# Conformer layer of an eight-core encoder: the norm in half blocks, the gate products on GpSimd, the statistics in six slices

**Trace summary.** One profiled execution on the slowest core, in us unless ns is written; L12 is line 12 of the kernel. 1 busy time (PEld: TensorE's weight loads), 2 busy tenths in 40 slices (PEclk: granted clock), 3 DMA queues, 4 the chain that ended last, 5 costly groups with the idle time before them and its releaser, 6 DMA issues.

```text
span 2308.9 us, 36374 instructions; the slowest of 8 cores (2287.0 to 2308.9 us)
## 1 busy us (share of the span) xinstructions
PE 2077.5 (90%) x12543; PEld 1083.4 (47%) x12543; DVE 1221.2 (53%) x1956; ACT 788.3 (34%) x1357; POOL 255.2 (11%) x431
## 2 busy tenths in 40 slices
PE   2996999999899999999989498888677998999998
PEld 1432555554455555555444255544333454555544
DVE  1464553223466666665244267765486245786534
ACT  4561233323511111111463133334344345444322
POOL 2233201100101111100002000000110001111000
PEclk9998999999999999999999799998898999999999
DMA  9500926734753333333335878887333347334324
GB/s 192 133 20 9 142 33 127 105 73 136 134 114 56 56 56 56 56 47 53 112 110 95 141 132 146 150 144 124 61 63 93 112 125 122 61 61 61 79 83 151
DMA packets 184322, 220.83 MB, mean 96 GB/s; under 512 B 84720, under 2 KB 104304, under 8 KB 183536
## 3 DMA queue, kind: packets, MB, share of 16 engines
q0 software_dynamic: 55008, 102.00, 29.7%
q1 hardware_dynamic: 129136, 116.51, 20.2%
HBM read 266.99 MB, written 53.43 MB: 139 GB/s over the span
## 4 chain that ended last, share of the span: by engine, by line
PE 73%; DMA 8%; DVE 7%; ACT 4%; issue 4%; SPq 2%; POOL 1%; DVEq 0%; ACTq 0%; POOLq 0%
PE ps L385 35%; PE ps L428 19%; PE ps L520 6%; PE ps L594 5%; PE ps L464 4%; DMA big<-gbuf 3%; PE ps L533 2%; DMA big<-xt 2%; DMA big<-w_ada 2%; SPq L1426 2%; DVE big L1201 2%; DVE big L1203 1%; ACT big L806 1%; PE ps L408 1%; ACT big L662 1%
## 5 line engine op out<-in xcount | busy, mean ns | idle before, releaser
L385 PE MATMUL ps<-big 128*128 128x512 bf16 (+4 forms) x5248 | 845.4, 317 | 56.9 <-DMA big<-w_ada 27.0
L385 PEld LDWEIGHTS ps<-big 128*128 128x128 bf16 x5248 | 431.9, 98 | 437.8 <-issue 62.7
L428 PE MATMUL ps<-big 128*128 128x512 bf16 (+5 forms) x2560 | 490.0, 345 | 5.2 <-DVE big L1169 5.2
L520 PE MATMUL ps<-big 128*128 128x492 bf16 (+1 forms) x1920 | 374.9, 356 | 41.4 <-ACT big L797 25.2
L428 PEld LDWEIGHTS ps<-big 128*128 128x128 bf16 x2560 | 239.6, 98 | 233.5 <-issue 9.3
L520 PEld LDWEIGHTS ps<-big 128*128 128x128 bf16 x1920 | 180.3, 101 | 220.7 <-issue 72.8
L939 DVE SCALAR_TENSOR_TENSOR big<-ps,big 128x512 f32<-128x512 f32 (+4 forms) x192 | 108.9, 581 | 326.1 <-PE ps L428 307.7
L630 ACT ACTIVATE big<-big 128x512 bf16<-128x512 f32 (+4 forms) x200 | 109.3, 556 | 352.8 <-DVE big L939 326.0
L464 PE MATMUL ps<-big 128*128 128x512 bf16 (+1 forms) x576 | 131.3, 388 | 19.9 <-DMA big<-w_v 13.4
L761 ACT ACTIVATE big<-ps 128x512 bf16<-128x512 f32 (+2 forms) x80 | 42.0, 525 | 288.8 <-PE ps L385 288.7
L662 ACT ACTIVATE big<-big 128x512 bf16<-128x512 f32 (+3 forms) x192 | 137.2, 752 | 9.8 <-DVE big L902 6.0
(11 more groups left out here) (127 smaller groups left out, 1712.2 us busy)
## 6 DMA issues: line engine op xcount, KB each, us to landing
big<-w_ada POOLq DMA_DIRECT2D x96, 256.0 KB, 8.6
xbuf<-big SPq DMA_DIRECT2D x72, 256.0 KB, 2.0
big<-xbuf SPq DMA_DIRECT2D x72, 256.0 KB, 3.1
big<-w_in_b POOLq DMA_DIRECT2D x64, 256.0 KB, 9.6
big<-w_in_c POOLq DMA_DIRECT2D x48, 256.0 KB, 8.2
gbuf<-big SPq DMA_DIRECT2D x16, 548.0 KB, 8.7
big<-gbuf SPq DMA_DIRECT2D x128, 68.5 KB, 5.1
ybuf<-big SPq DMA_DIRECT2D x16, 540.0 KB, 3.9
```

Source lines behind the costliest of these rows:

```text
L385: ins = pe.matmul(out, lhsT=lhs(k), rhs=rhs(k), start=(k == 0), stop=(k == n - 1))
L428: ins = pe.matmul(bank(b)[:, 0:w if l != 2 or t < LT else 192], lhsT=w8[e // 8][:, e % 8, :], rhs=rhs, start=(k == 0), stop=(k == 15))
L520: ins = pe.matmul(bank(b)[:, 0:w], lhsT=w8[:, k, :], rhs=HT[:, k, o:o + w], start=(k == 0), stop=(k == 7))
```

**Timings so far.**

- time, three runs: 2302.39, 2306.01, 2533.93 us; median 2306.01
- the profiled execution: time 2310.43 us; span of its slowest core 2308.9 us
- spans of the eight cores: 2287.0 to 2308.9 us
- PE, DVE, ACT, POOL busy: 90%, 53%, 34%, 11% of the span
- chain that ended last: PE 73%, DMA 8%, DVE 7%, ACT 4%
- layer three's gate half: about 1590 to 1781 us; output projection from 1781 us
- PE, DVE, ACT, POOL busy, 1700 to 1740 us: 28.03, 33.08, 19.18, 6.37 of 40 us

**Task.**

```python
# layer 2 of 4: Conformer convolution module, E = 2048 channels
a, ag, z = jnp.split(jnp.einsum('bsd,de->bse', h, w_in_c), 3, axis=-1)
glu = a * jax.nn.sigmoid(ag)
ext, conv_c_new = with_history(glu, hist_c, CCONV_W - 1)
y = causal_depthwise_conv(ext, w_conv_c) + b_conv_c      # 31 taps
y = jax.nn.silu(layer_norm(y, ln_c_g, ln_c_b))           # over all 2048 channels
out = jnp.einsum('bse,ed->bsd', y * jax.nn.silu(z), w_out_c)
x = x + gate * out
```

**Modification.** The norm of a block is done in two halves of 1080 columns, with `LT_` freed by halves. The gate products go from DVE to GpSimd, which now runs them between its weight loads. The statistics go in six slices of 360 columns; the squares of block 15 are not added to `S2` by DVE but summed by TensorE straight from the bf16 squares, the squares of the mean go from DVE to ScalarE, and the statistics' matmuls stand ahead of z block 4 instead of behind its second tile. The roots (Ln, Exp) go by halves and stand before z tile 24 instead of 28.

```diff
-LN_AT = 30
+LN_AT = 28
+HALF = [slice(0, 1080), slice(1080, 2160)]
+SLICE = [slice(360 * i, 360 * i + 360) for i in range(6)]
 def pe_stats(pe):
+    cv_sum.wait_ge(pe, (14, 1))
+    for i, o in enumerate(SLICE):
+        cv_sum.wait_ge(pe, (15, i // 3))
+        b = claim(pe, ("st", 0, i), st_dve, "mu%d" % i)
+        pe.matmul(bank(b)[:, 0:360], lhsT=onesf, rhs=S1[:, o], start=True, stop=True)...
+        b = claim(pe, ("st", 1, i), st_dve, "var%d" % i)
+        pe.matmul(bank(b)[:, 0:360], lhsT=onesf, rhs=S2[:, o], start=True, stop=False)
+        cv_sq.wait_ge(pe, (15, i // 3))
+        pe.matmul(bank(b)[:, 0:360], lhsT=onesb, rhs=SQC[:, o], start=False, stop=True)...
 def pe_c(pe):
-                if c == 4 and t == 1:
-                    pe_stats(pe)
+            if c == 3:
+                pe_stats(pe)
 def act_conv_sq(act, c):                      # block 15 by halves
+    for h, o in enumerate(HALF):
+        act.activation(out=SQC[:, o], in_=YS[:, c, o], func=AF.Square, ...)
 def act_z(act, c, t):
             elif c == 4:
-                cv_sum.wait_ge(act, (15, 1))
+                st_mm.wait_ge(act, (1, 5))
-def act_ln(act, c):
-    ln_x.wait_ge(act, (c, 1))
-    act.activation(out=YS[:, c, 0:YW], in_=LT_, func=AF.Silu, ...)
+def act_ln(act, c, h):
+    o = HALF[h]
+    ln_x.wait_ge(act, (c, h, 1))
+    act.activation(out=YS[:, c, o], in_=LT_[:, o], func=AF.Silu, ...)
+def act_mean_sq(act):
+    for i, o in enumerate(SLICE):
+        st_dve.wait_ge(act, "mu%d" % i)
+        act.activation(out=LT_[:, o], in_=MU[:, o], func=AF.Square)...
+def act_root(act, h):                         # Ln, then Exp, of RS[:, HALF[h]] after "max%d" % h
 def act_c(act):
-                if 5 * c + t == LN_AT - 2:    # Ln and Exp of the whole RS
-                if 5 * c + t == LN_AT + 3 * k and k < 16:
-                    act_ln(act, k)
-                    k += 1
+                if (c, t) == (4, 0):
+                    act_mean_sq(act)
+                if (c, t) == (4, 4):
+                    for h in range(2):
+                        act_root(act, h)
+                for h in range(2):
+                    k = (5 * c + t - LN_AT - 2 * h) // 3
+                    if 0 <= k < 16 and 5 * c + t == LN_AT + 3 * k + 2 * h:
+                        act_ln(act, k, h)
                 act_z(act, c, t)
 def dve_conv_sums(dve, c):                    # block 15: S1 alone, by halves
 def dve_stats(dve):                           # by halves: three means, three variances, one max
-def dve_gate_mul(dve, c):
-    ln_act.wait_ge(dve, c)
-    cz_act.wait_ge(dve, (c, LT))
-    dve.tensor_tensor(out=YS[:, c, 0:YW], in0=YS[:, c, 0:YW], in1=ZS[c % 6], op=ALU.mult)...
 def dve_c(dve):
         for c in range(16):
+            for h, o in enumerate(HALF):
+                if c > 0:
+                    ln_act.wait_ge(dve, (c - 1, h))
+                dve.scalar_tensor_tensor(out=LT_[:, o], in0=YS[:, c, o], scalar=pv_("bcC")[:, c:c + 1], in1=MU[:, o], ...)
+                st_act.wait_ge(dve, "rs%d" % h)
+                ln_x.wait_ge(dve, (c, h, 0))
+                dve.tensor_tensor(out=LT_[:, o], in0=LT_[:, o], in1=RS[:, o], op=ALU.mult)...
-            if c >= 1:
-                dve_gate_mul(dve, c - 1)
-        dve_gate_mul(dve, 15)
+def pool_gates(pool, i):
+    for c in range(16):
+        while i < len(plan) and not waits_for(i, c + 4):
+            pool_fetch(pool, i, i + 1)
+            i += 1
+        ln_act.wait_ge(pool, (c, 1))
+        cz_act.wait_ge(pool, (c, LT))
+        pool.tensor_tensor(out=YS[:, c, 0:YW], in0=YS[:, c, 0:YW], in1=ZS[c % 6], op=ALU.mult)...
+    return i
+def waits_for(i, c):
+    start, n = plan[i][2:4]
+    for s in range(start - NS, start - NS + n):
+        _, _, _, _, sg, ev = plan[taker[s]]
+        if sg is o_mm and ev[0] == 2 or sg is cz_mm and ev[0] > c or sg is ada_mm and ev[0] == 3 and ev[1] // 2 + 2 > c:
+            return True
+    return False
 def pool_program(pool):
+    # weight loads in order up to z block 1's, then:
+    pool_fetch(pool, pool_gates(pool, z_at + 2), len(plan))
```

More of the change, by code:

```diff
@@ L537, in pe_stats @@
     def pe_stats(pe):
[L538 to L542, removed]
+        cv_sum.wait_ge(pe, (14, 1))
+        for i, o in enumerate(SLICE):
+            cv_sum.wait_ge(pe, (15, i // 3))
+            b = claim(pe, ("st", 0, i), st_dve, "mu%d" % i)
+            pe.matmul(bank(b)[:, 0:360], lhsT=onesf, rhs=S1[:, o], start=True, stop=True).then_inc(*st_mm.inc((0, i)))
+            b = claim(pe, ("st", 1, i), st_dve, "var%d" % i)
+            pe.matmul(bank(b)[:, 0:360], lhsT=onesf, rhs=S2[:, o], start=True, stop=False)
+            cv_sq.wait_ge(pe, (15, i // 3))
+            pe.matmul(bank(b)[:, 0:360], lhsT=onesb, rhs=SQC[:, o], start=False, stop=True).then_inc(*st_mm.inc((1, i)))
     def pe_c(pe):
@@ L773, in act_conv_sq @@
             cv_sum.wait_ge(act, (c - 1, 1))
-        act.activation(out=SQC, in_=YS[:, c, 0:YW], func=AF.Square, bias=pv_("bcC")[:, c:c + 1]).then_inc(*cv_sq.inc(c))
+        if c < 15:
+            act.activation(out=SQC, in_=YS[:, c, 0:YW], func=AF.Square, bias=pv_("bcC")[:, c:c + 1]).then_inc(*cv_sq.inc(c))
+            return
+        for h, o in enumerate(HALF):
+            act.activation(out=SQC[:, o], in_=YS[:, c, o], func=AF.Square, bias=pv_("bcC")[:, c:c + 1]).then_inc(*cv_sq.inc((c, h)))
     def act_z(act, c, t):
@@ L802, in act_z @@
                            func=AF.Silu).then_inc(*cz_act.inc((c, t)))
-    def act_ln(act, c):
-        ln_x.wait_ge(act, (c, 1))
-        act.activation(out=YS[:, c, 0:YW], in_=LT_, func=AF.Silu, scale=pv_("gC")[:, c:c + 1], bias=pv_("bC")[:, c:c + 1]).then_inc(*ln_act.inc(c))
+    def act_ln(act, c, h):
+        o = HALF[h]
+        ln_x.wait_ge(act, (c, h, 1))
+        act.activation(out=YS[:, c, o], in_=LT_[:, o], func=AF.Silu, scale=pv_("gC")[:, c:c + 1], bias=pv_("bC")[:, c:c + 1]).then_inc(*ln_act.inc((c, h)))
+    def act_mean_sq(act):
+        for i, o in enumerate(SLICE):
+            st_dve.wait_ge(act, "mu%d" % i)
+            act.activation(out=LT_[:, o], in_=MU[:, o], func=AF.Square).then_inc(*st_act.inc("mu2%d" % i))
+    def act_root(act, h):
+        o = HALF[h]
+        st_dve.wait_ge(act, "max%d" % h)
+        act.activation(out=RS[:, o], in_=RS[:, o], func=AF.Ln, bias=EPS).then_inc(*st_act.inc("ln%d" % h))
+        st_act.wait_ge(act, "ln%d" % h)
+        act.activation(out=RS[:, o], in_=RS[:, o], func=AF.Exp, scale=-0.5).then_inc(*st_act.inc("rs%d" % h))
     def act_c(act):
@@ L822, in act_c @@
                     act_conv_sq(act, c - 3)
-        k = 0
         for c in range(16):
             for t in range(NT):
-                if 5 * c + t == LN_AT - 2:
[L827 to L832, removed]
-                if 5 * c + t == LN_AT + 3 * k and k < 16:
-                    act_ln(act, k)
-                    k += 1
+                if (c, t) == (4, 0):
[7 more added lines that the diff above has]
+                        act_ln(act, k, h)
                 act_z(act, c, t)
@@ L1113, in dve_conv_sums @@
         Y = YS[:, c, 0:YW]
-        if c == 0:
+        if c == 15:
+            cv_sum.wait_ge(dve, (14, 1))
+            for h, o in enumerate(HALF):
+                dve.scalar_tensor_tensor(out=S1[:, o], in0=Y[:, o], scalar=bc, in1=S1[:, o], op0=ALU.add, op1=ALU.add).then_inc(*cv_sum.inc((c, h)))
+        elif c == 0:
             dve.tensor_scalar_add(out=S1, in0=Y, scalar1=bc).then_inc(*cv_sum.inc((c, 0)))
@@ L1152, in dve_stats @@
     def dve_stats(dve):
[L1153 to L1164, removed]
-    def dve_gate_mul(dve, c):
-        ln_act.wait_ge(dve, c)
-        cz_act.wait_ge(dve, (c, LT))
-        dve.tensor_tensor(out=YS[:, c, 0:YW], in0=YS[:, c, 0:YW], in1=ZS[c % 6], op=ALU.mult).then_inc(*c_gate.inc(c))
+        for h in range(2):
+            for i in range(3 * h, 3 * h + 3):
+                st_mm.wait_ge(dve, (0, i))
+                dve.tensor_scalar_mul(out=MU[:, SLICE[i]], in0=bank(bank_of["st", 0, i])[:, 0:360], scalar1=1.0 / E).then_inc(*st_dve.inc("mu%d" % i))
+            for i in range(3 * h, 3 * h + 3):
+                st_act.wait_ge(dve, "mu2%d" % i)
+                st_mm.wait_ge(dve, (1, i))
+                dve.scalar_tensor_tensor(out=RS[:, SLICE[i]], in0=bank(bank_of["st", 1, i])[:, 0:360], scalar=1.0 / E, in1=LT_[:, SLICE[i]],
+                                         op0=ALU.mult, op1=ALU.subtract).then_inc(*st_dve.inc("var%d" % i))
+            st_dve.wait_ge(dve, "var%d" % (3 * h + 2))
+            dve.tensor_scalar_max(out=RS[:, HALF[h]], in0=RS[:, HALF[h]], scalar1=0.0).then_inc(*st_dve.inc("max%d" % h))
     def dve_c(dve):
@@ L1190, in dve_c @@
         dve_conv_sums(dve, 15)
-        ada = 4
-        dve_ada2(dve, 3, 4)
         dve_stats(dve)
-        st_act.wait_ge(dve, 1)
+        ada = 3
         for c in range(16):
-            while ada + 1 <= (LN_AT + 3 * c) // 5:
+            for h, o in enumerate(HALF):
+                if c > 0:
```

(24 more changed lines are left out.)

**Outcome.** Run time went up by 1.5%.

The changed kernel took 2339.1 us, against 2302.39 and 2306.01 us before: ratio 1.0147, 95% interval 1.0114 to 1.018. It is slower by 1.5%, about 35 us; the forecast was 21 us faster.

What follows compares the result with a forecast made beforehand. The prediction took a DVE and ScalarE loop over one buffer, 7.37 us a block, as the bound. It summed -32 - 9 + 6 + 19, with some 5 us of z tiles hidden, to about -21 us: 2285 us, range 2266 to 2304.

Steps and rivals of the forecast that it cites:

- that fits under the period: Norm of the sixteen blocks: GpSimd's gate product, about 4.6 us, runs beside DVE's work within its period of about 5.35 us.
- the forecast's -32 and +6: Norm: half buffers bring sixteen blocks to 86 us, 32 us less; z block 6's wait for the first gate product adds 6 us.
- The slower way: Norm: GpSimd and DVE slow each other, products 8 us, DVE operations a third longer, end about 2325 us; 0.03 slower by over 2%.
- Its list of GpSimd's work: GpSimd, in order: before product c it issues every weight load whose ring slot z block c+4 frees; product 11 awaits last z tile.
- The period of the half blocks: Norm loop: with two half buffers the period falls from 7.37 us to DVE's own, about 5.35 us with gaps.
- The tail of five products behind the last z tile: Before the output projection: products 11 to 15 follow one by one, 23 us against 4 us before, counted as +19.
- The first norm: Start of the norm: statistics ahead of z block 4 and roots four tiles earlier bring it about 9 us earlier.
- Everything behind: Output projection and all after it: should shift unchanged.
- the term of 5 us for hidden z tiles: TensorE's z tiles: some 5 us of them now hidden, counted in the sum.

**Why the prediction was wrong.**

**The main cause.** The kernel is slower because GpSimd's gate products and the two-input operations of DVE's norm took turns instead of running side by side, and because the loads that were reordered to make room for the products delay the stage. With the products cut from 2160 columns to 16, and every wait and the order kept, the kernel took 2283.6 us, 55.5 us less than the changed kernel's 2339.1; with the products on DVE 2299.5, 39.6 us less; with the old order of loads alone 2320.1, 19.0 us less. By stages, the products cost 38.6 us between the first and the last scaling and 14.0 us behind it (against the run with the products cut), and the order of the loads 17.2 us ahead of the statistics. With the products on DVE and the old order of loads together it took 2285.2 us against 2309.8 us of the kernel before on the same chip, so what is left of the change (half blocks, six slices, earlier roots) gains about 1%, on two executions.

**The step that failed: "that fits under the period".** The prediction put a product of 4.6 us on GpSimd beside DVE's 5.35 us per block and took the longer. In fact the two times nearly add. A product alone takes 3.8 us; a DVE operation that meets it ends 1.1 us after it, and lasts 4.7 to 5.3 us instead of 1.34 (subtracting the mean) or 1.28 (scaling). Eleven such meetings cost 39.9 us. From the first to the last scaling the changed kernel took 132.9 us, where the forecast's terms give about 92 (86 for sixteen blocks and 6 for one wait for the first product); it took 94.3 us once the products were cut. The kernel before took 115.2 us, so with the products out of the way the half blocks save 20.9 us (the forecast's -32 and +6 make -26), and the products cost 38.6 us there. With the products on DVE the saving is only 2.6 us (112.6 us): a saving of the forecast's size needed the products elsewhere at no cost to DVE, and that is the step that failed.

The Trainium skill states a rule for this in "SBUF — State Buffer", section "Who interferes with whom": a DVE instruction with two SBUF inputs takes the second one through a read interface that it shares with GpSimd, so it contends with a GpSimd instruction that reads SBUF, and the shared ports are an exclusive lock. The trace agrees: 4.87 us against 1.34 for the subtraction (a bf16 and an f32 input), 4.68 us against 1.28 for the scaling (two f32 inputs). Which of the two goes first can't be read from the recorded starts, as an operation recorded 0.25 us ahead of a product also waited for all of it. The time to compare was product plus norm, 3.8 + 5.35 = 9.15 us a block (an estimate; 8.8 us was measured where a product met DVE), against 7.37 before. No run here tries a DVE operation with one input beside a product.

**The slower way was named, but with the wrong form.** The prediction gave 2325 us for products of 8 us and DVE operations a third longer, a sharing of speed. What happens is a taking of turns: 53 of 64 DVE operations kept their length, eleven grew to 3.6 to 4 times it, and a product grew by at most 1.4 us (5.17 against 3.8). Its price in DVE's time was 39.9 us on 83.8, nearly a half and not a third.

**The step that was missing: the order of the loads.** The prediction has no term for the time before the statistics. Its list of GpSimd's work looked at the waits ahead of each product, but not at the loads ahead of the first one. There all table loads were drawn ahead of the z blocks' loads; 16 loads of 256 KB then left in 8.5 us, just when the convolution's input was due, and TensorE waited once for 24.9 us. The slowest read of that input landed 23.8 us after its issue, against 6.9 before. With the old order the longest such wait is 5.0 us and the statistics start 17.2 us earlier (1608.2 against 1625.4; in the kernel before they start at 1613.1).

**What was right.** The period of the half blocks (about 5.35 us) holds where GpSimd is idle. The tail of five products behind the last z tile was forecast at 23 us, 19 more than before; it is 19.2 us of products, and the stretch from the last scaling to the last product grew by 13.8 us. The first norm was put 9 us earlier; the stretch from the statistics to the first scaling is 14.6 us shorter, and with the old order of loads the statistics also start 4.9 us earlier than before. Everything behind shifted almost unchanged (+1.9 us). No run measures by itself the term of 5 us for hidden z tiles. The prediction put the tail down to the order of GpSimd's work alone, but another order does not help: with GpSimd issuing weight loads only one z block ahead of a product instead of four, two products instead of five stood at the end, and the kernel took 2336.9 us, within the spread of the executions. In these two orders a product cost about as much in the norm, where it held DVE for 3.6 us, as in the tail, where it took 3.8 us.

**What to carry to other kernels.**

Before moving an elementwise product from DVE to GpSimd, ask what DVE does meanwhile: if those operations have two inputs in SBUF, as here, add the two engines' times instead of taking the longer (3.8 us of product to 5.35 us of norm here), and compare with what the product costs on DVE (1.28 us here). In the trace, look for operations of one line whose longest is a multiple of their median and that end just behind a GpSimd operation; the waiting is shown as busy time, and no list of waits has it. When loads are regrouped to make an engine's program simpler, look at what they are issued behind, and at which other transfers are due when they all leave at once.

**What the runs showed of the hardware that was not expected.**

A bf16 product of 128x2160 on GpSimd takes 3.78 to 3.80 us when DVE is idle, 1.75 ns a column with everything in it; the f32 forms of the kernel before gave 2.08 ns, so the forecast of 4.6 us was too long. The wait works in both directions: a product that came up during a DVE operation took up to 5.17 us. ScalarE was not held: its Silu of a half block took 1.29 us beside a running product (1679.60 us) as elsewhere. And a delay of about 17 us at the statistics reached the end of the kernel whole (15 to 19 us between the kernels with either order of loads), although TensorE was busy for only 28 to 30 of every 40 us in the stage between.
